# A gated-delta scan: the transposed inverse updated by products instead of turned and copied

### What is the reference?

```python
    lmat = jnp.where(strict, jnp.einsum('...id,...jd->...ij', kb, kc) * decay, 0.0)
    eye = jnp.broadcast_to(jnp.eye(C, dtype=jnp.float32), lmat.shape)
    tmat = lax.linalg.triangular_solve(eye + lmat, eye, left_side=True, lower=True)
    u = tmat @ (vc * bc[..., None])
    w = tmat @ (kb * jnp.exp(gc)[..., None])
    ...
    def step(s, xs):
        q_, k_, u_, w_, g_, a_ = xs
        v_new = u_ - w_ @ s
        o = (q_ * jnp.exp(g_)[..., None]) @ s + a_ @ v_new
        g_last = g_[..., -1:]
        s = s * jnp.exp(g_last)[..., None] + jnp.einsum('bhcd,bhce->bhde', k_ * jnp.exp(g_last - g_)[..., None], v_new)
        return s, o
```

### Which lines change?

The transposes between levels and ScalarE's copies of them are gone, except at the start of a tile. In their place TensorE makes a third product per level, `yy` by `xt`, which is the transpose of the second, and VectorE subtracts it from `xt`. The first product of a level now waits for VectorE's update of `x`, and the second also for the update of `xt`, which has a new semaphore. The third product stands ahead of `rows` and `turn`, where the transposes stood behind them. VectorE's updates of `xt` stand ahead of its decay work at level 0. The new semaphore needs room, so semaphores of the first stage are cleared in a later one.

```diff
--- before.py
+++ after.py
@@ -63,6 +63,7 @@
         silu_ready, sq_ready, sq_used = sem("silu_ready"), sem("sq_ready"), sem("sq_used")
         ada_prod, ada_ready, ada_t, mod_ready = sem("ada_prod"), sem("ada_ready"), sem("ada_t"), sem("mod_ready")
         inv_ready, rstd_ready, dve_step = sem("inv_ready"), sem("rstd_ready"), sem("dve_step")
+        T["spent"] = [ld_c, *ld_x, ld_b, silu_ready, sq_ready, sq_used, ada_prod, ada_ready, ada_t, mod_ready, inv_ready, rstd_ready, dve_step]
         shsc = T["zaT"][0:9].rearrange("p j t -> p (j t)")[:, 0:2 * D_MODEL]
         hT, gate, ones, ident = T["hT"], T["gate"], T["ones"], T["ident"]
         ada = [(shsc, n * 512) for n in range(4)] + [(gate, n * 512) for n in range(2)]
@@ -986,6 +987,8 @@
                         sp.dma_start(st[:], T["in"]["conv_state"]).then_inc(ld_c, 16)
                         sp.dma_start(cwt[:], T["in"]["conv_w"]).then_inc(ld_c, 16)
                         sp.dma_start(ab[:], T["in"]["gdn_ab"]).then_inc(ld_g, 16)
+                for spent in T["spent"]:
+                    sp.sem_clear(spent)
                 sp.wait_ge(tail_ready, NF)
                 sp.dma_start(T["out"]["conv_p"], tail[:, :, 0:3]).then_inc(st_out, 16)
                 sp.dma_start(T["out"]["conv_s"], tail[:, :, 3:].rearrange("p f (b t) -> p f b t", b=NB)).then_inc(st_out, 16)
@@ -1206,6 +1209,7 @@
         row_prod, dec_part, dec_in, dec_ready = sem("row_prod"), sem("dec_part"), sem("dec_in"), sem("dec_ready")
         t_done, t_out, kk_done, lt_part, lt_ready = (sem(n) for n in ("t_done", "t_out", "kk_done", "lt_part", "lt_ready"))
         mm_done, xt_out, dv_out, chain_mm, chain_ev, s_part = (sem(n) for n in ("mm_done", "xt_out", "dv_out", "chain_mm", "chain_ev", "s_part"))
+        t_upd = sem("t_upd")
         step, og_out, state_done, tile_done, at_ready = sem("sstep"), sem("og_out"), sem("state_done"), sem("tile_done"), sem("at_ready")
         qkv, ab_t, ident, ones, og = T["qkv"], T["ab_t"], T["ident"], T["ones"], T["og"]
         pair_rows = [slice(0, HD), slice(HD, P)]
@@ -1352,7 +1356,10 @@
                         if li == 0 and not first_tile(t):
                             pe.wait_ge(tile_done, t)
                         for a in range(2):
-                            pe.wait_ge(xt_out, count(t, 2 * NL, 2 * li + a + 1))
+                            if li == 0:
+                                pe.wait_ge(xt_out, count(t, 2, a + 1))
+                            else:
+                                pe.wait_ge(dv_out, count(t, 4 * NL, 4 * li - 1 + a))
                             for h in hh(a):
                                 mm = pe.matmul(A[0:m, product_bank(li, a), h % 4 * P:h % 4 * P + m], lt[0:m, h, 0:m], x[0:m, h, 0:m])
                             mm.then_inc(mm_done, 1)
@@ -1360,21 +1367,22 @@
                             pe.wait_ge(at_ready, count(t, 2, 2))
                         for a in range(2):
                             pe.wait_ge(dv_out, count(t, 4 * NL, 4 * li + a + 1))
+                            if li:
+                                pe.wait_ge(t_upd, count(t, 2 * (NL - 1), 2 * (li - 1) + a + 1))
                             for h in hh(a):
                                 l_, r_ = (xt, yy) if li < nl - 1 else (yy, xt)
                                 mm = pe.matmul(Bk[0:m, a, h % 4 * P:h % 4 * P + m], l_[0:m, h, 0:m], r_[0:m, h, 0:m])
                             mm.then_inc(mm_done, 1)
 
+                        if li < nl - 1:
+                            for a in range(2):
+                                for h in hh(a):
+                                    mm = pe.matmul(A[0:m, a, h % 4 * P:h % 4 * P + m], yy[0:m, h, 0:m], xt[0:m, h, 0:m])
+                                mm.then_inc(mm_done, 1)
                         if m_next and li == 0:
                             rows(t, 1, smp_next, m_next)
                         if m_next and 2 <= li <= 4:
                             turn(t, 1, m_next, ((0, 1), (2,), (3, 4))[li - 2])
-                        if li < nl - 1:
-                            for a in range(2):
-                                pe.wait_ge(dv_out, count(t, 4 * NL, 4 * li + 3 + a))
-                                for h in hh(a):
-                                    mm = pe.transpose(A[0:m, a, h % 4 * P:h % 4 * P + m], x[0:m, h, 0:m], ident[0:m, 0:m])
-                                mm.then_inc(mm_done, 1)
 
                     if not smp:
                         if first_tile(t):
@@ -1466,8 +1474,9 @@
 
                     for li in range(levels_of(smp)):
                         for a in range(2):
-                            act.wait_ge(mm_done, count(t, 6 * NL, 6 * li + a + 1))
-                            act.activation((x if li == 0 else xt)[0:m, 4 * a:4 * a + 4, 0:m], A[0:m, turn_bank(li, a), :].rearrange("p (h t) -> p h t", h=4)[:, :, 0:m], ACT.Copy).then_inc(xt_out, 1)
+                            if li == 0:
+                                act.wait_ge(mm_done, count(t, 6 * NL, a + 1))
+                                act.activation(x[0:m, 4 * a:4 * a + 4, 0:m], A[0:m, turn_bank(0, a), :].rearrange("p (h t) -> p h t", h=4)[:, :, 0:m], ACT.Copy).then_inc(xt_out, 1)
                         if m_next and li == 1:
                             decay(t, 1, m_next)
                         if m_next and li in (2, 3):
@@ -1548,6 +1557,12 @@
                             p_ = Bk[0:m, a, :].rearrange("p (h t) -> p h t", h=4)[:, :, 0:m]
                             dst = x if li < nl - 1 else xt
                             dve.tensor_tensor(dst[0:m, hs, 0:m], dst[0:m, hs, 0:m], p_, ALU.subtract).then_inc(dv_out, 1)
+                        if li < nl - 1:
+                            for a in range(2):
+                                hs = slice(4 * a, 4 * a + 4)
+                                dve.wait_ge(mm_done, count(t, 6 * NL, 6 * li + 7 + a))
+                                p_ = A[0:m, turn_bank(li + 1, a), :].rearrange("p (h t) -> p h t", h=4)[:, :, 0:m]
+                                dve.tensor_tensor(xt[0:m, hs, 0:m], xt[0:m, hs, 0:m], p_, ALU.subtract).then_inc(t_upd, 1)
                         if m_next and li == 0:
                             decay(t, 1, smp_next, m_next)
```

### What does the profiler show before the change?

One profiled execution on the slowest core, in us unless ns is written; L12 is line 12 of the kernel. 1 busy time (PEld: TensorE's weight loads), 2 busy tenths in 40 slices (PEclk: granted clock), 3 DMA queues, 4 the chain that ended last, 5 costly groups with the idle time before them and its releaser, 6 DMA issues. The chain is left out here.

```text
span 2104.8 us, 26625 instructions
## 1 busy us (share of the span) xinstructions
PE 1913.8 (91%) x9550; PEld 1338.8 (64%) x9550; DVE 842.6 (40%) x1705; ACT 456.2 (22%) x1053; POOL 114.9 (5%) x222
## 2 busy tenths in 40 slices
PE   6899999799999987699996799999977999999998
PEld 2355669676777764466664788888843666666443
DVE  1410010588777762103365455665576100110133
ACT  2000100456555550201222222222201000000011
POOL 0000000000000002000000221111100000000000
PEclk9999999999999997899997899999996999999999
DMA  7303102113000003211002000000002300010021
GB/s 277 152 0 137 63 3 81 42 43 144 1 0 1 0 27 132 64 40 40 21 20 16 21 1 0 0 0 0 1 3 80 140 30 31 30 60 0 20 76 49
DMA packets 57676, 97.36 MB, mean 46 GB/s; under 512 B 17868, under 2 KB 45941, under 8 KB 53429
## 3 DMA queue, kind: packets, MB, share of 16 engines
q1 hardware_dynamic: 52782, 85.67, 12.0%
q10 hardware_dynamic: 3504, 6.42, 0.9%
q0 software_dynamic: 1312, 4.20, 0.6%
HBM read 87.88 MB, written 12.55 MB: 48 GB/s over the span
## 5 line engine op out<-in xcount | busy, mean ns | idle before, releaser
L169 PE MATMUL ogP<-hT,ow 128*128 128x352 f32 x768 | 231.7, 462 | 10.1 <-DMA oo<-in_w_o 10.1
L169 PE MATMUL gfP<-hT,gw 128*128 128x352 f32 x768 | 229.4, 462 | 5.9 <-DMA gw<-in_w_feat 5.9
L169 PEld LDWEIGHTS ogP<-hT,ow 128*128 128x128 f32 x768 | 146.8, 191 | 93.6 <-DMA oo<-in_w_o 11.7
L169 PEld LDWEIGHTS gfP<-hT,gw 128*128 128x128 f32 x768 | 146.6, 191 | 87.5 <-DMA gw<-in_w_feat 6.1
L788 PE MATMUL poP<-kvt,ppT 128*128 128x128 f32 x1056 | 155.9, 282 | 18.9 <-ACT ppT L846 12.1
L788 PEld LDWEIGHTS poP<-kvt,ppT 128*128 128x128 f32 x1056 | 132.9, 192 | 32.3 <-issue 11.5
L761 PE MATMUL sP<-zbT,qb 128*128 128x512 f32 (+3 forms) x384 | 140.6, 476 | 6.2 <-DVE ss L872 4.3
L1357 PE MATMUL psA<-x,lt 128*128 128x128 f32 (+1 forms) x784 | 100.4, 282 | 15.2 <-ACT xt L1470 13.3
L169 PE MATMUL featP<-hT,w 128*128 128x352 f32 x384 | 113.9, 459 | 0.0
L829 ACT ACTIVATE ss<-ss,nm 128x640 f32<-128x640 f32 (+7 forms) x128 | 94.0, 735 | 84.0 <-DVE nm L879 84.0
L1357 PEld LDWEIGHTS psA<-x,lt 128*128 128x128 f32 (+1 forms) x784 | 91.6, 193 | 24.8 <-ACT xt L1470 20.9
(11 more groups left out here) (335 smaller groups left out, 2513.7 us busy)
## 6 DMA issues: line engine op xcount, KB each, us to landing
xc<-in_w_ada SPq DMA_DIRECT2D x4, 2048.0 KB, 11.5
gw<-in_w_feat SPq DMA_DIRECT2D x7, 1024.0 KB, 4.8
ow<-in_w_gm SPq DMA_DIRECT2D x7, 1024.0 KB, 4.7
xc<-in_cmp_pool SPq DMA_DIRECT2D x48, 128.0 KB, 2.6
hT<-in_xT SPq DMA_DIRECT2D x8, 528.0 KB, 6.8
kvt<-in_w_ada SPq DMA_DIRECT2D x2, 2048.0 KB, 15.4
w<-in_w_feat SPq DMA_DIRECT2D x4, 1024.0 KB, 5.0
cmp_w<-in_cmp_w SPq DMA_DIRECT2D x2, 2048.0 KB, 11.0
```

The lines of the kernel that those rows point to most:

```text
L169: mm = pe.matmul(out[:, b, 0:TB], w[:, k, ft * P:(ft + 1) * P], x[:, k, b * TB:(b + 1) * TB], start=(k == 0), stop=(k == KT - 1))
```

### What were the times without the change?

| | |
|---|---|
| time, median of 3 runs | 2113.69 us (2107.34 to 2126.0) |
| span of the profiled execution | 2104.8 us |
| TensorE busy | 1913.8 us, 91% |
| VectorE busy | 842.6 us, 40% |
| ScalarE busy | 456.2 us, 22% |
| GpSimd busy | 114.9 us, 5% |
| first product of a level, L1357 | 100.4 us busy in the whole kernel |
| scan, first and last product at L1357 | 1180.8 and 1548.2 us from the span's start |

### What was expected?

The prediction took TensorE to bound the scan; products 28.5, next-tile work 4.2 and exposed decay 1.5 us made 34.2 us, 3.4 more per tile, about +27 us over eight prompt tiles: 2141 us, range 2128 to 2151.

### Faster or slower?

Slower: a run takes 0.87% more time than it did.

The changed kernel took 2131.76 us (median of 14 runs, 2128.37 to 2148.66), the kernel before 2112.37 us (median of 14). The ratio is 1.0087, with a 95% interval from 1.0059 to 1.0116: slower by 0.87%, which is 18.4 us of 2112.37.

What follows compares the result with a forecast made beforehand.

Steps and rivals of the forecast that it cites:

- TensorE bounds the scan, so the swap is paid for in its time: Scan, one tile: TensorE busy 43.26 of 46.00 us, so work moved from its transposes to its products costs its time.
- VectorE has room for the extra subtraction: Scan, one tile: VectorE is busy only 27.18 us of 46.00, so it can take the added subtraction.
- The decay is exposed by about 1.5 us: Before the next level's second product: VectorE's decay work, hidden by one product of 1.94 us, leaves TensorE idle about 1.5 us.
- The sum of the levels: First five levels of a tile: 28.5 + 4.2 + 1.5 = 34.2 us, against 30.86 before, 3.4 us more per tile.
- the last tile, which prepares only 32 rows: Last prompt tile of the scan: said to add nothing, though eight prompt tiles were counted for about +27 us.
- The chances: Whole kernel: faster by over 1% 0.03, within 1% 0.22, slower by over 1% 0.75.

### Why was the prediction right in its sign and range, and too high in its size?

**The measured loss, and its cause.** The change makes the kernel slower by 0.87% (interval 0.59% to 1.16%), about 18 us. It lies in the scan, which grew by 20.8 us in the trace, 2.67 us for each tile of 128 tokens but the last (46.20 to 48.87 us). Two things make it up. The first is a wait of TensorE of 1.70 us a tile, at the second product of level 1, for a mask that VectorE makes only after 2.5 us of decay work for the next tile. With the decay cut to 8 of 128 columns the wait was gone, and a tile took 47.17 us instead of 48.87. The second is the third product of a level, which is longer than the transposes together with the idle time around them that it replaced: with the decay wait gone, a tile was still 0.97 us longer than before. About 0.3 us of the decay wait was there before the change (2.25 us from level 1's first product to its second, where the last tile, with next to no decay, had 1.95). Without it the split is about 1.4 us for the added wait and 1.3 us for the third products. That 0.3 is read from the trace; the kernel before was not run with a short decay.

**"TensorE bounds the scan, so the swap is paid for in its time": right.** A third product of eight heads issues in 1.79 us, eight transposes in 0.87 (read where eight turns of the same shape stand ahead of the next group; four take 0.43 to 0.44). Over five levels that is 4.6 us more work a tile. But only 0.97 us reached the tile once the decay was out of the way. The transposes had left TensorE idle: from a transpose's start to the next level's first product were 1.28, 1.38, 2.12, 1.34 and 1.28 us, 7.40 in all, which is 3.05 more than five times 0.87, spent in waits for `x` and for ScalarE's copy. Five third products take 8.95 us and leave none, 1.55 us more. Of that, 0.4 us came back between the first and the second products, most of it the 0.3 us of decay wait named above, and 0.15 us in the rest of the tile. When the kernel before made its transposes as products with the identity, and kept ScalarE's copy, a tile went from 46.20 to 47.70 us: more than with the third product and no decay to wait for (47.17), 0.3 of the 0.5 us because the copy still came late in one level. So dropping the copy is worth up to about 0.5 us a tile, and the added work costs more than that.

The Trainium skill (TensorE: Matmul & The Clock Gate, section Terms) says that the transpose mode is four times faster for FP32, and not against what. Here a transpose took about half the time of a product, 0.87 us against 1.79 for eight heads.

**"VectorE has room for the extra subtraction": right on average, and not where it mattered.** VectorE is busy 34.34 of 49.00 us in the changed scan. In level 1 its queue is what TensorE waits for. In the changed kernel's own order the added updates of `xt` are not part of that wait: they end before the decay, and VectorE idles 1.23 us until the decay rows are there. What is exposed is the decay, because its rows now come directly ahead of level 1's first product, which alone is left to hide it. With the old order of the rows and the decay put back in the changed kernel, the wait was still 1.07 us, since then the updates, 1.28 us, stand between the decay and the mask. The old order without those updates, in the kernel before with its transposes made as products, exposed none (1.89 us from product to product). So either the late rows or the added updates are enough for a wait of over 1 us. The prediction named only the first, and in the changed kernel it is the first.

**"The decay is exposed by about 1.5 us": right, slightly low.** The forecast took the 3.4 us that the kernel before needed from the end of the decay rows to level 1's second product, and let one product hide 1.94 of them. The wait was 1.66 us, and the distance from level 1's first product to its second 3.61 us, 1.70 more than without the decay.

**The sum of the levels was too high.** This is the term that was mis-sized. I put a level's three products at 1.94, 1.89 and 1.87 us, and they took 1.92, 1.88 and 1.79 on average. I put the decay rows at 1.87 and each turn at 0.47 us, and they took 1.79 and 0.44. The 1.87 and 0.47 are the busy times of a group's weight loads in the trace of the kernel before, taken for the distance to the next group's start. The predicted 34.2 us for five levels (28.5 of products, 4.2 of work for the next tile, 1.5 of wait) were 33.63 (about 28.0, 4.0 and 1.7). The rest of a tile was 0.1 us shorter as well. So a tile cost 2.67 us more and not 3.4 (34.2 less 30.86 is 3.34), and the eight 20.8 us and not 27. The forecast was at odds with itself on the last tile, which prepares only 32 rows: it stood among the eight tiles that make 27 us, and in the next sentence it was said to add nothing. Its five levels grew by 2.06 us (28.56 to 30.62), with next to no decay to wait for.

**The chances.** I gave 0.75 to slower by over 1% and 0.22 to within 1%. The measured 0.87% is within 1%, by an interval that reaches over it. A bound of 1% is 21 us here, the forecast of 27 us was only 6 us above it, and an error of 0.1 us in the length of one step that occurs forty times is worth 4 us. The chance of slower by over 1% was too high for that.

**What stays open.** The two profiled executions differ by 4.7 us more than the scan explains. The medians do not (19.4 us against 20.8), so it may be no more than which executions were profiled. The granted clock between 800 and 900 us was 0.80 in the changed kernel and 0.83 before, in a stage that the change leaves alone but for the clears of semaphores. The clears were not tried by themselves. The old transposes made as products, which has no clears, also had a granted clock of 0.80 there, and its scan began 2.6 us later than the kernel before's; so the clears are not needed for such a difference. No two executions of one kernel were compared there.

### What carries over to other kernels?

Price a swap of a transpose and copy for a product on the engine that bounds the stage, by the distance from start to start: what is gained is mainly the idle time around the old step, here 3.05 us a tile against 4.6 us of added work. Then walk the queue of the other engine through the one level in which side work is threaded in: VectorE's average load of 70% hid a queue that cost as much (about 1.4 us a tile more than before) as the swap itself (about 1.3 us). Side work whose result is needed late belongs behind the operation (here the mask of a product) that the bounding engine waits for next: moving one such instruction of 1.23 us took 1.26 us off the wait.

### What did the runs show of the hardware?

For 128 x 128 in 32-bit floats, a transpose by `pe.transpose` is recorded as one matmul per head and a product with the identity as two: eight heads issued in 0.87 against 1.79 us. What I had not expected is in the stages around the scan. The profiled executions of these kernels came to the scan 2.1 to 5.8 us later than the kernel before (first `yy` mask at 1184.9 to 1188.6 against 1182.8 us), with no difference there but the clears of semaphores, and 2.6 us later in the one kernel that has no clears. So a change of 1 us a tile has to be read from the tile itself.
